# Attention: every preparation and turn through one bank, at every second step

**Trace summary.** How to read it: one execution, slowest core, us unless ns; L and a number is a source line. 1 busy time by engine, 2 the same in 40 slices (tenths; PEclk the granted TensorE clock), 3 DMA queues, 4 the chain that set the end, 5 groups by cost and what they waited for, 6 DMA issues and landing times.

```text
span 990.3 us, 17776 instructions; the slowest of 8 cores (982.6 to 990.3 us)
## 1 busy us (share of the span) xinstructions
PE 828.8 (84%) x5968; PEld 450.4 (45%) x5968; DVE 573.3 (58%) x894; ACT 601.0 (61%) x1118; POOL 174.8 (18%) x196
## 2 busy tenths in 40 slices
PE   1789889989765888889999988998977588887995
PEld 0344444534443555553445444553545355555442
DVE  0598746772786354533657474667278645553376
ACT  2652556764598888782432155675569888787333
POOL 1020000067465000001000000007756400000000
PEclk9999989999787999999999999999977799999998
DMA  8891202200000890008661120220000096000045
GB/s 177 247 132 29 33 1 38 32 23 1 1 1 1 160 268 2 2 2 164 183 149 14 21 32 1 39 33 22 1 1 1 1 207 220 2 1 2 1 152 189
DMA packets 46210, 63.99 MB, mean 65 GB/s; under 512 B 5318, under 2 KB 25338, under 8 KB 46042
## 3 DMA queue, kind: packets, MB, share of 16 engines
q1 hardware_dynamic: 25034, 43.52, 14.0%
q0 software_dynamic: 20224, 18.99, 13.4%
q10 hardware_dynamic: 864, 0.35, 0.1%
HBM read 64.74 MB, written 17.45 MB: 83 GB/s over the span
## 4 chain that ended last, share of the span: by engine, by line
PE 57%; ACT 17%; DVE 11%; issue 9%; POOL 2%; DMA 2%; SPq 0%; DVEq 0%; ACTq 0%; POOLq 0%
PE psa L367 19%; PE psa L715 11%; ACT xn_sb L835 6%; PE psa L654 5%; PE psa L619 4%; PE psa L483 4%; ACT ring L835 3%; PE psa L386 2%; DMA xT_sb<-xT 2%; PE psa L642 2%; PE psa L375 2%; DVE scr_sb L1026 2%; PE psa L637 1%; PE psa L674 1%; DVE ring L1183 1%
## 5 line engine op out<-in xcount | busy, mean ns | idle before, releaser
L367 PE MATMUL psa<-xn_sb,ring 128*128 128x512 bf16 (+1 forms) x1112 | 255.4, 387 | 1.8 <-ACT scr_sb L788 1.8
L367 PEld LDWEIGHTS psa<-xn_sb,ring 128*128 128x128 bf16 (+1 forms) x1112 | 110.6, 100 | 135.4 <-issue 16.5
L835 ACT ACTIVATE xn_sb<-psa 128x1024 bf16<-128x1024 f32 (+2 forms) x160 | 139.4, 895 | 26.7 <-PE psa L654 20.3
L742 ACT ACTIVATE xn_sb<-xT_sb 128x512 bf16<-128x512 f32 x96 | 58.8, 627 | 100.6 <-DVE xT_sb L1237 85.5
L1026 DVE SCALAR_TENSOR_TENSOR scr_sb<-scr_sb,vec_sb 128x1024 f32<-128x1024 f32 x72 | 92.1, 1283 | 36.2 <-ACT scr_sb L788 30.8
L1271 POOL DMA_DIRECT2D ring<-w_in x14 | 12.5, 894 | 491.8 <-PE psa L367 229.0
L654 PE MATMUL psa<-xn_sb,scr_sb 128*128 128x512 bf16 x240 | 68.6, 356 | 13.9 <-ACT xn_sb L835 4.6
L835 ACT ACTIVATE ring<-psa 128x1024 bf16<-128x1024 f32 (+1 forms) x80 | 71.7, 896 | 12.5 <-PE psa L654 9.1
L654 PE MATMUL psa<-xn_sb,ring 128*128 128x512 bf16 x240 | 66.1, 345 | 13.9 <-ACT xn_sb L835 8.7
L1237 DVE TENSOR_TENSOR xT_sb<-xT_sb,psa 128x512 f32<-128x512 f32 x64 | 43.8, 684 | 57.0 <-PE psa L715 56.9
L983 DVE SCALAR_TENSOR_TENSOR xn_sb<-xT_sb,vec_sb,scr_sb 128x512 bf16<-128x512 f32 x64 | 43.8, 744 | 32.4 <-ACT scr_sb L751 32.4
(11 more groups left out here) (182 smaller groups left out, 1546.2 us busy)
## 6 DMA issues: line engine op xcount, KB each, us to landing
xT_sb<-xT SPq DMA_DIRECT2D x64, 256.0 KB, 13.3
x1T<-xT_sb SPq DMA_DIRECT2D x32, 256.0 KB, 4.1
xT_sb<-x1T SPq DMA_DIRECT2D x32, 256.0 KB, 12.8
outT<-xT_sb SPq DMA_DIRECT2D x32, 256.0 KB, 2.3
ring<-w_in POOLq DMA_DIRECT2D x6, 1024.0 KB, 17.1
ring<-w_in POOLq DMA_DIRECT2D x6, 768.0 KB, 7.4
ring<-w_out POOLq DMA_DIRECT2D x2, 1024.0 KB, 18.6
scr_sb<-w_out POOLq DMA_DIRECT2D x4, 512.0 KB, 27.8
```

The lines of the kernel that those rows point to most:

```text
L367: ins = pe.matmul(ps[psi][0:m, :], lhsT=W(s, kc, c0, m), rhs=XN(tb, kc), start=kc == 0, stop=kc == 7)
L742: act.activation(out=XN(tb, c), in_=XT(c, tb * 512, 512), func=AF.Square).then_inc(*sq_ok.did(n, tb, c))
L835: act.activation(out=PT(p)[:, 0:w], in_=psa[:, (p % 2) * 1024:(p % 2) * 1024 + w], func=AF.Exp, scale=scale).then_inc(*p_act.did(l, p))
```

**Timings so far.**

- time, median of 3 (lowest, highest): 990.36 us (989.23, 992.35)
- time of the profiled execution: 991.88 us
- its span, slowest core (all cores): 990.3 us (982.6 to 990.3)
- TensorE / VectorE / ScalarE busy, share of the span: 84% / 58% / 61%
- attention of layer 0: from about 325 to 447 us
- TensorE / ScalarE / VectorE busy in 375 to 385 us: 8.21 / 8.15 / 4.64 us of 10
- granted TensorE clock from 335 to 448 us: 1.00
- scores of L654, idle of TensorE until the exponentials of L835: 19.7 us in both layers
- exponentials of L835, idle of ScalarE until the scores of L654: 29.4 us in both layers

**Computes.**

```python
q = (rmsnorm(c_qa) @ w_qb).reshape(b, s, 6, 64 + 32)      # q_rope = apply_rope(q[..., 64:])
kv = (rmsnorm(c_kv) @ w_kvb).reshape(b, s, 6, 64 + 64)    # k_nope, v; k_rope is shared by the heads
sc = (einsum('bqhd,bkhd->bhqk', qn, k_nope) + einsum('bqhr,bkr->bhqk', qr, k_rope)) * scale
pr = softmax(where(kpos <= qpos, sc, -inf))
o  = einsum('bhqk,bkhd->bqhd', pr, v)
y_c = o.reshape(b, s, 384) * silu(c_z)
out = x + concat([y_a, y_b, y_c]) @ w_out
```

**Change tried.** A step may now have at most one piece of side work: the queries of a block, one piece of the keys of the next head, or the turn of a finished block. They stand at steps 1, 3, 5, ... 19 of a head's 20, in a table with one row for heads of even and one for heads of odd number, and all go through bank 6 in one order, in which each waits until VectorE has emptied the bank of the last. Before, queries stood at steps 1, 3, 7 and 13, the four key pieces at 8, 9, 10 and 11, and the turns at the first step of a block, in bank 7, which attention now leaves unused. The queries keep their steps. The scores, the value products and the blocks are as they were, and each piece does the same work as before.

```diff
@@ -119,7 +119,6 @@
         psa = st.enter_context(nc.psum_tensor("psa", [128, 8 * 512], F32))
         ps = [psa[:, i * 512:(i + 1) * 512] for i in range(8)]
         psh = [p.bitcast(BF16) for p in ps]
-        psb = psh[7]
 
         ident_f = cf[:, 0:128]
         tri_f = cf[:, 128:256]
@@ -341,22 +340,25 @@
         last_of = {x[0]: p for p, x in enumerate(P)}
         scale = (64 + 32) ** -0.5
 
-        def preps_at(bi, i):
+        def side_at(bi, i):
 
             h, qb = blocks[bi]
-            out = []
-            if i == 1 and bi + 2 < len(blocks):
-                out.append(("q", bi + 2))
-            if h + 1 < 6 and qb == 2 and i in (2, 3, 4, 5):
-                out.append(("k", h + 1, i - 2))
-            return out
+            s = (0, 2, 6, 12)[qb] + i
+            if h % 2 == 0:
+                x = {1: ("q", 4 * h + 2), 3: ("q", 4 * h + 3), 5: ("t", 4 * h - 2), 7: ("q", 4 * h + 4), 9: ("t", 4 * h - 1),
+                     11: ("k", h + 1, 0), 13: ("q", 4 * h + 5), 15: ("k", h + 1, 1), 17: ("k", h + 1, 2), 19: ("k", h + 1, 3)}.get(s)
+            else:
+                x = {1: ("q", 4 * h + 2), 3: ("q", 4 * h + 3), 5: ("k", h + 1, 0), 7: ("q", 4 * h + 4), 9: ("t", 4 * h),
+                     11: ("k", h + 1, 1), 13: ("q", 4 * h + 5), 15: ("t", 4 * h + 1), 17: ("k", h + 1, 2),
+                     19: ("k", h + 1, 3)}.get(s)
+            if x is None or (x[0] == "k" and x[1] > 5) or (x[0] != "k" and not 0 <= x[1] < len(blocks)):
+                return []
+            return [x]
 
         preps = [("k", 0, 0), ("k", 0, 1), ("k", 0, 2), ("k", 0, 3), ("q", 0), ("q", 1)]
-        preps += [x for p in range(len(P)) for x in preps_at(P[p][0], place[p])]
-
-        def turn_at(bi, i):
-
-            return bi - 2 if i == 0 and bi >= 2 and blocks[bi - 2][0] % 2 == 1 else None
+        sides = preps + [x for p in range(len(P)) for x in side_at(P[p][0], place[p])] + [("t", 22), ("t", 23)]
+        assert sorted(x[1] for x in sides if x[0] == "q") == list(range(24)) and sum(x[0] == "k" for x in sides) == 24
+        assert [x[1] for x in sides if x[0] == "t"] == [b for h in (1, 3, 5) for b in range(4 * h, 4 * h + 4)]
 
 
         def tensor(pe):
@@ -624,13 +626,18 @@
                     if i >= 10:
                         prep(l, preps[i - 10])
 
-            def prep(l, x):
-
-                n = preps.index(x)
+            def side_free(l, x):
+
+                n = sides.index(x)
                 if n >= 1:
-                    on.wait_ge(*prep_ok.at(l, *preps[n - 1]))
+                    y = sides[n - 1]
+                    on.wait_ge(*(yt_ok.at(l, y[1]) if y[0] == "t" else prep_ok.at(l, *y)))
                 if n == 6:
                     on.wait_ge(*yb_ok.at(l, 13))
+
+            def prep(l, x):
+
+                side_free(l, x)
                 if x[0] == "q":
                     h, qb = blocks[x[1]]
                     for kc in range(2):
@@ -679,12 +686,9 @@
 
                     h, qb = blocks[bi]
                     on.wait_ge(*yc_ok.at(l, bi))
-                    if bi == 4:
-                        on.wait_ge(*yb_ok.at(l, 14))
-                    if bi >= 5:
-                        on.wait_ge(*yt_ok.at(l, bi - 1 if qb else bi - 5))
+                    side_free(l, ("t", bi))
                     for t in range(4):
-                        ins = pe.transpose(out=psb[:, t * 128:(t + 1) * 128], in_=ytok(qb, t), identity=ident_b)
+                        ins = pe.transpose(out=psh[6][:, t * 128:(t + 1) * 128], in_=ytok(qb, t), identity=ident_b)
                     ins.then_inc(*tr_mm.did(l, bi))
 
                 for p in range(len(P)):
@@ -692,11 +696,11 @@
                     if p + 2 < len(P):
                         scores_qk(l, p + 2)
                     pv(p)
-                    for x in preps_at(P[p][0], place[p]):
-                        prep(l, x)
-                    t = turn_at(P[p][0], place[p])
-                    if t is not None:
-                        turn(t)
+                    for x in side_at(P[p][0], place[p]):
+                        if x[0] == "t":
+                            turn(x[1])
+                        else:
+                            prep(l, x)
                     if p == 0:
                         turn1(l, 15)
                 turn(22)
@@ -1186,9 +1190,6 @@
             def attention(l):
                 rec, o = MC2["rec"], MC2["o"]
 
-                def prep(x):
-                    first(l, x)
-
                 on.wait_ge(*ssd_mm.at(l, 15, "diag"))
                 dve.tensor_copy(out=KT(l, 1)[0:64, :], in_=MC["KT"][0:64, :]).then_inc(*prep_ok.did(l, "k2"))
 
@@ -1212,17 +1213,17 @@
                 def turn(bi):
                     h, qb = blocks[bi]
                     on.wait_ge(*tr_mm.at(l, bi))
-                    dve.tensor_copy(out=YT(5 + h // 2, qb * 512, 512), in_=psb[:, 0:512]).then_inc(*yt_ok.did(l, bi))
+                    dve.tensor_copy(out=YT(5 + h // 2, qb * 512, 512), in_=psh[6][:, 0:512]).then_inc(*yt_ok.did(l, bi))
 
                 for p in range(len(P)):
                     bi, i = P[p][0], place[p]
                     if i == 0 and bi >= 1:
                         finish(bi - 1)
-                    for x in preps_at(bi, i):
-                        prep(x)
-                    t = turn_at(bi, i)
-                    if t is not None:
-                        turn(t)
+                    for x in side_at(bi, i):
+                        if x[0] == "t":
+                            turn(x[1])
+                        else:
+                            first(l, x)
                 finish(23)
                 turn(22)
                 turn(23)
```

**Predicted.** In attention ScalarE's 0.92 us a step was taken to set the pace, stretched to 1.32 where key pieces wait for their bank. Removing that wait gave 990.4 - 17.4 + 1 = 974 us, range 968 to 982.

**Outcome.** The edit saved 1.6% of the run time.

| | before | after |
|---|---|---|
| time, median (lowest, highest) | 990.69 us (989.23, 992.35), 4 runs | 975.14 us (972.97, 976.54), 4 runs |
| ratio, after to before | | 0.9842, 95% interval 0.982 to 0.9864 |
| attention of layer 0 (median of 8 cores) | 122.8 us | 113.6 us |
| attention of layer 1 | 122.7 us | 113.8 us |
| both, added core by core | 245.5 us | 227.3 us |

Attention is counted here from the start of its first exponential to the end of its last (321.9 to 444.9 us for layer 0 on core 7 before), in the profiled execution of each kernel; the medians of parts need not add up to the time of the slowest core. Some executions of these kernels take 3 to 9% longer, at a lower granted clock on one die, and the ratios and intervals leave them out. The kernel is 15.6 us faster. Attention became 18.1 us shorter, and 1.5 us of that were given back by what follows it.

A forecast was written before the change was run, and what follows sets the result against it.

The forecast's parts named there:

- The main cause: Attention: four consecutive key pieces in one bank wait for VectorE, putting steps 1.32 us apart instead of 0.92.
- Reading a part without the cause: Attention: head 4's stretch takes 10.15 us, head 5's without key pieces 8.41; 1.74 us a head, 17.4 us in all.
- The two worries: Attention: head 5 short for lacking late query pieces, transposes queuing 0.1 us for each of 40: 994 us; slower 0.03.
- Turned blocks: Attention: turned blocks leave steps next to query pieces, worth about 1 us in all.
- The step that missed: Attention: key pieces at tight full steps, TensorE 0.91 us against ScalarE 0.92, may give 1 to 2 us back.
- the forecast's terms: Attention: 17.4 us saved on key pieces, about 1 on turned blocks, 1 to 2 possibly given back at tight steps.
- the net 974: Whole kernel: 990.4 - 17.4 + 1 = 974 us, the attention saving reaching the end because the projections wait for it.

**Why the prediction was right, and where a step of it missed.**

**The main cause.** The kernel became faster because the four key pieces of each next head no longer follow one another through one PSUM bank. A piece was one matmul of 0.38 us and a copy by VectorE of 0.69 us, with 0.1 to 0.15 us of signalling behind each; the next piece could only start then, so the pieces ran 1.32 us apart, while a full step of attention needs 0.92 us of ScalarE. TensorE works in order, so the waiting piece held back the scores behind it, and with them the exponentials. The prediction named this cost, and it is what the runs show. With the key pieces alone moved apart, the kernel took 975.1 us, the same as with the whole change (975.14); with the turned blocks alone moved it took 991.28, no difference from before (ratio 0.9992, 0.9978 to 1.0007).

**It is the bank, not the crowding.** With the key pieces left at their four consecutive steps, but through two banks in turn, the kernel took 974.91 us. So the work fits there, at a price of about 0.6 us of attention (229.35 us against 228.8 with the pieces apart); what did not fit was one round trip of 1.32 us in each step. A step between two pieces, or a second bank, removes the same wait.

The Trainium skill, page "Perfetto Trace Analysis", section "Matmuls", says that independent matmul groups should go round different PSUM banks, so that emptying one overlaps the next. The run with two banks agrees (974.91 us); the one with spaced pieces shows that one bank does as well where other matmuls lie between.

**Reading a part without the cause.** The prediction took the size of the gain from the head that makes no keys: the stretch of nine steps from the third block on took 8.41 us there and 10.15 with keys, 1.74 us a head, 17.4 us for ten heads. After the change the stretch takes 8.47 us with keys. Most key pieces now lie outside it, but the whole head says the same: four of the five heads with keys became 1.67 to 1.79 us shorter from first exponential to first exponential (median of the cores, both layers). That step held.

**The two worries.** The prediction feared that the last head was short because it also makes fewer queries. That was unfounded: the other heads keep all their queries and, over that stretch, came within 0.06 us of what the last head took before. It also feared that the turned blocks would queue in the shared bank, at 0.1 us for each of 40 transposes. The two layers turn 24 blocks by four transposes each, so the count was off, and no such queue formed: ahead of their transposes TensorE waits for VectorE only at the end of each layer's attention, 3.1 us in all before (core 7) and after (core 0).

**Turned blocks.** About 1 us was forecast for taking them away from query pieces. With them alone moved, attention lost 1.2 us in the two layers; with them left in their old place beside the new places of the keys, attention took 228.8 us against 227.3. That step held too, but it is below what the time can show.

**The step that missed.** The prediction let key pieces at tight full steps give 1 to 2 us back, since TensorE's 0.91 us stands against ScalarE's 0.92. Nothing was given back there: attention fell by 18.1 us (245.5 to 227.3), where the forecast's terms leave 16.4 to 17.4. What was given back came from a place the prediction did not look at, behind attention: the last part, mostly the output projection, took 80.3 us instead of 78.8. On all eight cores the granted clock of the 10 us after the last exponential was 0.66 instead of 0.83. At two levels of 2.4 and 1.2 GHz that is 6.8 us at the low one instead of 3.4. The first 60 matmuls of the last output projection, from the first weight load to the 61st, took 14.3 to 14.5 us on the cores before and 15.3 to 15.7 after, while the 195 behind them took 47.27 us in both, so about 1.1 of the 1.5 us is the clock's; the rest lies in the last few us of the kernel, which differ more than that from core to core. The two errors nearly cancel, and that is luck: the net 974 met 975.1 for partly another reason.

**What stays open.** Why the low stretch was longer is not known. TensorE waits for VectorE's copies of the last turned blocks about the same two times before the output projection in both kernels (1.53 and 1.03 us before, 1.53 and 1.04 after, on core 7), so it is not a longer gap. With the new order in layer 0 alone, the clock of those 10 us was 0.83 and the last part 78.7 us again, so the new order in layer 1 has a part in it. But a denser attention alone does not bring it about. With the key pieces alone moved apart and with two banks, where attention became nearly as short, the clock of those 10 us was 0.66 on five and on four of the eight cores, on the others 0.83 or 1.00. And behind the attention of layer 0, which the change shortened as much, it was 0.66 on two cores, 0.83 on four and 1.00 on two before the change, and 0.66 on two and 0.83 on six after it. Each of these is one profiled execution. What the clock goes by was not isolated.

The Trainium skill, page "TensorE: Matmul & The Clock Gate", section "What's actually happening", says that a hardware monitor sets the clock by how busy TensorE has been recently, activity releasing the lower level. That the level fell around the two waits agrees. By that sentence a denser attention would not lengthen the low stretch, and no run here isolates that it does.

**What to carry to other kernels.**

Compare the round trip through a shared buffer (produce, signal, empty, signal; here 1.32 us) with the period of the loop that it rides in (here 0.92 us). Side work that returned to one buffer at every turn of the loop slowed it, because the first was longer than the second, although TensorE and ScalarE were busy only about 80% of the time; leaving a turn free and giving it a second buffer both took the wait away. A stretch of the same trace that lacks the suspected work, here the last head, gives the size of the gain before anything is built; and a saving in a dense stage should be followed into the stage behind it, where the clock may take a part back.

**What the runs showed of the hardware.**

The granted clock of the 10 us behind the last attention was the same on all eight cores within a kernel, 0.83 before and 0.66 after, with the same waits of TensorE in them. On core 7, in slices of 1 us, it was at 0.50 throughout 916 to 919 us before and throughout 894 to 900 us after. Over the runs profiled here, the first 60 matmuls of the last output projection, 512 columns each, took 12.76 us on cores whose clock stayed at 1.00 there, 14.1 to 14.5 where it averaged 0.83 over the 10 us, and 15.2 to 15.7 where it averaged 0.66.
